# Bias table of differential attention: sixteen products of 128 equal rows become two with one row a head, and the transfers to memory replicate the rows

## The edit

The products are made once for all heads: `rb` itself (33x8) is the stationary operand, so PSUM holds eight rows, one a head. There are two products, for the two halves of 320 columns, both behind the last tile of m = 2; two ScalarE copies of 8 partitions follow ahead of the tap of m = 3. The sixteen transfers stay sixteen and write the same bytes to the same places in all, but each writes sixteen copies for all eight heads, with a source access pattern that repeats each partition's row sixteen times. The two SBUF rows stay in use until the last of the transfers has landed. The final read of the table waits for two counters and not for sixteen.

```diff
@@ plan_mix
-            for h in self.mix_rows(m):
+            if m == 2:
                 for i in range(2):
-                    seat(self.bank[6 + i], "mix", "bias", h, i)
-                    seat(self.tmp.next(), "t", "mix", "bias", h, i)
+                    seat(self.bank[6 + i], "mix", "bias", i)
+                    seat(self.tmp.next(), "t", "mix", "bias", i)
@@ pe_mix
-                pe.matmul(self.place["mix", "bias", h, i][:, 0:320], self.rb[:, h:h + 1].broadcast_to([33, P]),
+                pe.matmul(self.place["mix", "bias", i][0:8, 0:320], self.rb[:, :],
                           self.onehot[:, 320 * i:320 * i + 320], start=True, stop=True).then_inc(
...
         for m in range(2, 8):
-            rows = self.mix_rows(m)
             for i in range(3):
                 tile(m, i)
-                if i < len(rows):
-                    bias(rows[i])
+            if m == 2:
+                bias()
@@ act_mix
-                act.activation(self.place[t][:, 0:320], self.place["mix", "bias", h, i][:, 0:320], ACT.Copy,
-                               scale=8.0).then_inc(*self.tick("bias_row", ("bias_row", h, i),
-                                                              ("free", "mix", "bias", h, i)))
+                act.activation(self.place[t][0:8, 0:320], self.place["mix", "bias", i][0:8, 0:320], ACT.Copy,
+                               scale=8.0).then_inc(*self.tick("bias_row", ("bias_row", i), ("free", "mix", "bias", i)))
...
-            for h in self.mix_rows(m):
-                bias(h)
+            if m == 3:
+                bias()
@@ sp_mix
-            for h in self.mix_rows(m):
+            for n in self.mix_rows(m):
                 for i in range(2):
-                    t = ("t", "mix", "bias", h, i)
-                    sp.wait_ge(*self.at("bias_row", h, i))
-                    sp.dma_start(bass.AP(scr.tensor, h * P * (TW + 1) + 320 * i, [[TW + 1, P], [1, 320]]),
-                                 self.place[t][:, 0:320]).then_inc(
-                        *self.tick(f"bias_out{h}{i}", ("bias_out", h, i), ("free", *t), by=16))
+                    sp.wait_ge(*self.at("bias_row", i))
+                    done = (), (("bias_out", i), ("free", "t", "mix", "bias", i))
+                    sp.dma_start(bass.AP(scr.tensor, 16 * n * (TW + 1) + 320 * i,
+                                         [[P * (TW + 1), 8], [TW + 1, 16], [1, 320]]),
+                                 self.place["t", "mix", "bias", i][0:8, 0:320].unsqueeze(1).broadcast_to([8, 16, 320])
+                                 ).then_inc(*self.tick(f"bias_out{i}", *done[n == 7], by=16))
@@ sp_dif
-        for m in range(8):
-            for i in range(2):
-                sp.wait_ge(*self.at("bias_out", m, i))
+        for i in range(2):
+            sp.wait_ge(*self.at("bias_out", i))
```

More of the change, by code:

```diff
@@ L2222, in pe_mix, with bias @@
         xin = self.xin(D0 + 8192)
-        def bias(h):
+        def bias():
             pe.wait_ge(*self.at("bias_in"))
             for i in range(2):
-                for w in self.freed("mix", "bias", h, i):
+                for w in self.freed("mix", "bias", i):
                     pe.wait_ge(*w)
-                pe.matmul(self.place["mix", "bias", h, i][:, 0:320], self.rb[:, h:h + 1].broadcast_to([33, P]),
+                pe.matmul(self.place["mix", "bias", i][0:8, 0:320], self.rb[:, :],
                           self.onehot[:, 320 * i:320 * i + 320], start=True, stop=True).then_inc(
-                    *self.tick("pe_bias", ("pe", "mix", "bias", h, i)))
+                    *self.tick("pe_bias", ("pe", "mix", "bias", i)))
         def tile(m, i):
@@ L2251, in back, with bias @@
                 *self.tick("e_hi", ("e_hi", m)))
-        def bias(h):
+        def bias():
             for i in range(2):
-                t = ("t", "mix", "bias", h, i)
-                act.wait_ge(*self.at("pe", "mix", "bias", h, i))
+                t = ("t", "mix", "bias", i)
+                act.wait_ge(*self.at("pe", "mix", "bias", i))
                 for w in self.freed(*t):
                     act.wait_ge(*w)
-                act.activation(self.place[t][:, 0:320], self.place["mix", "bias", h, i][:, 0:320], ACT.Copy,
-                               scale=8.0).then_inc(*self.tick("bias_row", ("bias_row", h, i),
-                                                              ("free", "mix", "bias", h, i)))
+                act.activation(self.place[t][0:8, 0:320], self.place["mix", "bias", i][0:8, 0:320], ACT.Copy,
+                               scale=8.0).then_inc(*self.tick("bias_row", ("bias_row", i), ("free", "mix", "bias", i)))
         self.act_entry(act, "mix", BLOCK["w_sc_in_2", KD - 1, 10])
```

## The program it belongs to

```python
def second_block(...):
    dist_bias = jnp.take(rel_bias, rel_bucket(jnp.arange(s)), axis=0)      # [512 distances, 8 heads]
    ...
def diff_attention(h, k, v, dist_bias, ...):
    def block(args):
        dist = q_pos[:, None] - k_pos[None, :]
        bias = jnp.take(bias_tab, jnp.maximum(dist, 0), axis=0).transpose(2, 0, 1)
        logits = jnp.einsum('bqhmd,bkhmd->bhmqk', qb, kf) * scale
        logits = logits + bias[None, :, None]
        logits = jnp.where((dist >= 0)[None, None, None], logits, -jnp.inf)
```

## The kernel as it stood

| | |
|---|---|
| median of 3 runs | 2021.4 us (2021.33 to 2022.42) |
| profiled execution | 2021.45 us, its span 2019.7 us |
| TensorE (PE) busy | 1964.7 us, 97% of the span |
| VectorE / ScalarE / GpSimd busy | 62% / 41% / 15% |
| granted TensorE clock, mean | 0.991 |
| share of the chain that ended last | PE 65%, VectorE 6%, ScalarE 3%, issue 2% |
| bias writes to memory | 16 of 160 KB |

### Profiler output for the unedited kernel

How to read it: one execution, slowest core, us unless ns; L and a number is a source line. 1 busy time by engine, 2 the same in 40 slices (tenths; PEclk the granted TensorE clock), 3 DMA queues, 4 the chain that set the end, 5 groups by cost and what they waited for, 6 DMA issues and landing times.

```text
span 2019.7 us, 27332 instructions
## 1 busy us (share of the span) xinstructions
PE 1964.7 (97%) x10578; PEld 1684.7 (83%) x10578; DVE 1251.6 (62%) x2227; ACT 834.2 (41%) x1391; POOL 310.0 (15%) x249
## 2 busy tenths in 40 slices
PE   8999999999899999999999999999999999999997
PEld 7898888887787987898888889887887988888896
DVE  6675666267565573467777623786663778775256
ACT  5233323244465432254444323555554444442343
POOL 1322332101232100010111110111112011110101
PEclk9999999999999999999999999999998999999998
DMA  4323222223111233323223322233111323233321
GB/s 167 95 79 98 84 81 92 84 84 96 63 35 50 86 98 109 118 74 105 78 100 104 126 94 77 81 105 107 44 47 59 105 79 99 97 102 116 101 70 60
DMA packets 54967, 179.02 MB, mean 89 GB/s; under 512 B 6295, under 2 KB 10903, under 8 KB 54840
## 3 DMA queue, kind: packets, MB, share of 16 engines
q1 hardware_dynamic: 54840, 177.29, 27.3%
HBM read 172.55 MB, written 4.72 MB: 88 GB/s over the span
## 4 chain that ended last, share of the span: by engine, by line
PE 65%; DVE 6%; ACT 3%; issue 2%; POOL 1%; DVEq 0%; ACTq 0%; POOLq 0%
PE pb L827 62%; DVE WL L808 1%; ACT WH L797 1%; PE pb L927 1%; PE pb L2700 1%; PE pb L2229 1%; PE pb L911 0%; DVE X L1008 0%; DVE T L2974 0%; ACT T L1864 0%; DVE FD L999 0%; DVE FR L2935 0%; PE pb L1744 0%; PE pb L2745 0%; PE pb L915 0%
## 5 line engine op out<-in xcount | busy, mean ns | idle before, releaser
L827 PE MATMUL pb<-FR,WH 128*128 128x512 f32 (+1 forms) x5100 | 1450.9, 370 | 16.4 <-DVE FR L1583 6.6
L827 PEld LDWEIGHTS pb<-FR,WH 128*128 128x128 f32 x5100 | 917.8, 189 | 177.5 <-issue 14.5
L827 PE MATMUL pb<-FR,WL 128*128 128x512 f32 (+1 forms) x2550 | 937.9, 368 | 0.0
L808 DVE TENSOR_TENSOR WL<-stage,WH 128x1024 fp32r<-128x1024 f32 (+1 forms) x311 | 401.2, 1307 | 410.9 <-ACT WH L797 409.8
L827 PEld LDWEIGHTS pb<-FR,WL 128*128 128x128 f32 x2550 | 482.7, 189 | 80.4
L797 ACT ACTIVATE WH<-stage 128x1024 fp32r<-128x1024 f32 (+1 forms) x311 | 319.4, 1050 | 114.4 <-PE pb L827 101.3
L827 PE MATMUL pb<-WH,FR 128*128 128x256 f32 x832 | 156.4, 285 | 1.4 <-DVE WL L808 1.4
L827 PEld LDWEIGHTS pb<-WH,FR 128*128 128x128 f32 x832 | 132.1, 192 | 2.6 <-DVE WL L808 2.0
L827 PE MATMUL pb<-FR 128*128 128x256 f32 (+3 forms) x752 | 123.6, 315 | 7.5 <-POOL FR L2140 4.5
L827 PEld LDWEIGHTS pb<-FR 128*128 128x128 f32 x752 | 111.8, 194 | 21.9 <-POOL FR L2140 5.6
L1284 POOL TENSOR_TENSOR acc<-acc,T 128x512 f32<-128x512 f32 (+1 forms) x53 | 63.6, 1200 | 418.2 <-ACT T L1255 275.1
(11 more groups left out here) (229 smaller groups left out, 1661.0 us busy)
## 6 DMA issues: line engine op xcount, KB each, us to landing
stage<-in_ws SPq DMA_DIRECT2D x310, 512.0 KB, 3.6
X<-in_xT SPq DMA_DIRECT2D x8, 256.0 KB, 6.5
FD<-in_decay SPq DMA_DIRECT2D x8, 256.0 KB, 3.8
FD<-scr SPq DMA_DIRECT2D x1, 2048.0 KB, 8.2
out_dram<-X SPq DMA_DIRECT2D x16, 128.0 KB, 1.7
scr<-FD SPq DMA_DIRECT2D x10, 160.0 KB, 5.1
FD<-in_rope_b SPq DMA_DIRECT2D x2, 512.0 KB, 3.5
FD<-in_pT SPq DMA_DIRECT2D x4, 256.0 KB, 5.5
```

The costliest lines, as they stand in the source:

```text
L808: dve.tensor_tensor(lo, src, hi.bitcast(F32), ALU.subtract).then_inc(*self.tick("w_lo", ("w_lo", u)))
L827: m = pe.matmul(out, l, r, start=first and i == 0, stop=last and i == n - 1)
```

## Timing with the edit

The changed kernel takes 2011.15 us (median of 6 runs) against 2021.37 us of the kernel before, run beside it. The profiled execution has a span of 2008.6 us.

What follows compares the result with a forecast made beforehand. The prediction took TensorE to bound the kernel where the change acts. Seven pairs of bias products at 1.49 us each save 10.4 us, all on the path: 2021.4 - 10.4 = 2011.0 us, range 2009.2 to 2013.2 us.

Steps and rivals of the forecast that it cites:

- The bound: Between 745 and 825 us the chain of waits holds only TensorE's products, weight tiles and bias products in turn.
- The size of a pair: On TensorE's chain, a pair holds 1.27 us and costs its successor 0.22 us: 1.49 us, seven pairs 10.4 us.
- The remaining pair: It moves up to the end of tile m = 2; nothing counted for eight output rows instead of 128.
- ScalarE's copies: Fourteen small copies fewer on ScalarE gain nothing, since its weight copies waited only for TensorE's release.
- The transfers: Same bytes and number, read from eight partitions in bursts of four behind the weight loads, expected to stay hidden.
- the landing times of the old transfers: Transfers before the change were taken to land in 5.1 us in the median and 8.2 us at worst.
- the buffers of the two bias rows: A group of three tiles, 16.3 us, passes before the last burst's buffers are wanted.
- the rival that the prediction named: Replicated reads make bursts 20.4 us, weight loads queue, four bursts give back 20 us, about 2031 us; chance of slower 0.04.

## Review

### Why the prediction was right, and what it did not price

It forecast 2011.0 us, between 2009.2 and 2013.2; 2011.15 us were measured. The mechanism of the gain was right. That the two numbers lie 0.15 us apart is in part luck: single runs of the changed kernel lie between 2009.25 and 2014.63 us, and the median of the kernel before moved by 1.3 us between two sets of runs.

**The main cause.** The change made the kernel faster because it took fourteen of sixteen small bias products off TensorE in a stage where nothing but TensorE sets the pace. With those fourteen products put back, and the new transfers and the fewer ScalarE copies kept, the kernel took 2022.78 us, the kernel before beside it 2022.65 us (ratio 1.000, interval 0.999 to 1.001). In the traces those seven pairs are worth 10.45 us of the stage, and the changed kernel is 10.2 us faster by the medians (2011.15 against 2021.37 us).

**The bound.** The prediction took the stage to be bound by TensorE, because the chain of waits held only its weight tiles and bias products. That held: behind the one pair that is left, weight tiles now run on the chain as one piece of 120.94 us.

**The size of a pair.** It priced a pair of bias products at its own 1.27 us plus 0.22 us by which the next tile was longer (5.66 against 5.44 us), 1.49 us in all, 10.4 us for seven pairs, and so 2011.0 us. The 1.27, the 0.22 and so the 1.49 us were seen again when the pairs were put back. Had it taken only the 1.27 us, it would have forecast 1.5 us too little gain; had it taken the summed record lengths (28 records of 455 ns in the mean), 12.7 us, it would have forecast 2.3 us too much, as the records overlap. In the trace of the kernel before, 740 to 830 us:

```profile
L2229 PE MATMUL pb<-FD 33*128 33x320 f32 x32 | 10.7, 455 | 0.0
L2229 PEld LDWEIGHTS pb<-FD 33*128 33x128 f32 x32 | 5.3, 186 | 4.1 <-issue 2.8
```

The remaining pair, with 8 rows out instead of 128, took 1.17 us instead of 1.27; it had been counted as equal. With this 0.10 us the seven pairs come to 10.53 us, against the 10.55 us by which the stage is shorter.

**ScalarE's copies.** It gave nothing for them, since ScalarE's weight copies waited only for TensorE. That held: the run with the products put back, which keeps the saving on ScalarE, is no faster than the kernel before.

**The transfers.** It expected them to stay hidden, which came true, but it reasoned from the landing times of the old transfers, which read 128 partitions, and had no price for the new form. It also misread the old times: the 5.1 us in the median and 8.2 us at worst include the one read of the finished table (2048 KB, 8.2 us) at 1360 us. The sixteen writes alone:

```profile
DMA to landing us min/median/max: 1.8/3.7/5.7
```

The new ones move at 50 to 51 GB/s. A transfer is 8 x 16 rows of 1280 bytes, 163.8 KB, so a burst of four takes about 13 us by that rate; the last one, issued from 805.72 us, moved bytes until about 819.8 us, which is 14 us. It fits because a group of three weight tiles lasts 16.3 us, and because the loads have slack behind it: those issued at 786.76 us are used at 800.50 us (the line below shows ScalarE's copies of these three units), 13.7 us later, while a load landed 4.4 us after its issue in the median.

ScalarE in the changed kernel (start, length, what):

```profile
800.50 2.94 ACT L797 ACTIVATE WH<-stage 128x1024 fp32r<-128x1024 f32 x3
```

The margin was smallest at the buffers of the two bias rows. The prediction saw that a group of tiles passes before they are wanted. VectorE writes into the first of them at 821.57 us, at most 1.8 us after the last burst had landed; with the transfers doubled, this same instruction waited 16.0 us for them:

```profile
821.57 0.68 DVE L2284 TENSOR_TENSOR FD<-pb,R 128x512 f32<-128x512 f32 x1
```

So the rival that the prediction named, bursts that outlast a group and starve the weights, was closer than its chance of 0.04 suggests. Twice the transfers from the same eight neighbouring partitions made it real: 2049.2 us, 38 us more. The prediction's sketch of the rival had used 5.1 us a transfer, the landing time of the old form, and thus 20.4 us a burst; the rate gives 3.2 us and 13.

**Why they are slow.** The eight rows lie on neighbouring partitions. With the rows four partitions apart, and the same packets and replication, the queue was empty some 7 us earlier, and doubled transfers from there ran at 174 GB/s and cost no time at all (2010.18 us). So it is the nearness that makes them slow; whether neighbouring rows that are not repeated would be as slow, no run shows. The DMA share of 0.43 to 0.45 is that of about 7 engines of 16. The Trainium skill (DMA: Bandwidth & Descriptors, "Why a DMA increments its semaphore by 16 and not by 1") states that a transfer uses the largest number of engines up to 16 that divides the slowest dimension of both patterns, here eight. The trace agrees roughly, with a share of 0.43 to 0.45 in the one form and 0.54 when the rows are apart, on either side of the half. On the nearness another page bears: the Trainium skill (SBUF — State Buffer, "Door 1: The DMA port swizzle") states that four neighbouring partitions share one port of about 27 GB/s, so partitions 0 to 7 reach two ports and 0, 4, ... 28 reach eight. An estimate from its figure, 54 GB/s for two ports, stands close above the measured 51 GB/s; for eight ports its table has about 218 GB/s, and 174 GB/s were measured, where the eight engines may be what limits. No run separated these last two, and none shows the ports themselves, only that spreading the rows helps.

### What to carry to other kernels

Where one engine fills the chain of waits, every small instruction on it counts with its own piece of the chain and with what it adds to its successor; read both from the chain, not from record lengths. When a change leaves the bytes of a transfer alone but reads them from fewer partitions, price the new form before trusting the old landing time, and compare the burst with the time until the queue is needed again. Before rows are replicated out of SBUF, try them four partitions apart, the one distance tried here: the kernel took no longer, and the bursts were more than three times as fast (174 against 51 GB/s). And watch the buffer that the rows sit in as well as the queue: it is free only when the last transfer has landed.

### What the runs showed of the hardware that was not expected

- Transfers that read eight neighbouring partitions, each row sixteen times, moved at 51 GB/s at a DMA share of 0.44; from partitions four apart the same packets moved at 174 GB/s at a share of 0.54.
- Behind slow transfers a single issue on SyncE's queue took far longer: up to 4.1 us in the changed kernel and, with the bursts doubled, up to 4.2 us and 3.3 us in the median, against 0.3 us for an undisturbed one. So a slow transfer also holds up the issuing of what stands behind it. The changed kernel's issues (first line) and half of those with the bursts doubled (min/median/max in ns):

```profile
L2340 SPq DMA_DIRECT2D scr<-FD x16: 316/335/4085, 755.7 to 808.3; - x16
L2344 SPq DMA_DIRECT2D scr<-FD x16: 323/3264/4200, 754.9 to 855.1; - x16
```

- Products of the same 320 columns and 33 rows in took 1.17 us a pair with 8 rows out instead of 1.27 us with 128 rows out; one record of the weight load took 86 ns instead of 186.
- After TensorE had stood idle for 7.6 of 10 us, its granted clock had a mean of 0.76 in the next 10 us, in which it was busy throughout and finished 35 products instead of 46.
